# Routed experts' gate and up product on 32-wide column tiles, with ring slots freed in two parts

**Profiler page.** The page is one execution under the profiler, slowest core; times in us unless marked ns, Lnnn a source line. Parts: engine busy times, 40 slices in busy tenths (PEclk is TensorE's granted clock), DMA queues, the critical chain, the costliest instruction groups (busy, mean ns, idle before and its releaser), DMA issues.

```text
span 1325.5 us, 16791 instructions
## 1 busy us (share of the span) xinstructions
PE 1205.9 (91%) x5168; PEld 743.7 (56%) x5169; DVE 575.0 (43%) x1330; ACT 409.6 (31%) x591; POOL 501.6 (38%) x438
## 2 busy tenths in 40 slices
PE   5998977778999999899999998999998999999993
PEld 4776655556888785454545554555554455455541
DVE  5768776663333344543333333333333333333320
ACT  4334336553222331022222222222222222222220
POOL 5435321000232210155435555455554445454542
PEclk9999988998999999999989999999999999999997
DMA  5311220002222235479979899899998989899983
GB/s 184 110 65 63 72 72 1 1 1 90 93 96 64 64 146 230 152 251 325 321 266 321 310 322 314 283 325 331 338 328 287 319 302 331 291 335 320 324 297 90
DMA packets 56293, 279.52 MB, mean 211 GB/s; under 512 B 6554, under 2 KB 6682, under 8 KB 31258
## 3 DMA queue, kind: packets, MB, share of 16 engines
q1 hardware_dynamic: 44922, 243.17, 48.7%
q0 software_dynamic: 11328, 35.79, 12.2%
HBM read 257.57 MB, written 25.69 MB: 214 GB/s over the span
## 4 chain that ended last, share of the span: by engine, by line
PE 66%; DMA 15%; DVE 10%; issue 5%; SPq 1%; ACT 1%; POOL 1%; POOLq 0%; ACTq 0%
PE banks L1687 25%; DMA ring<-in_we_down 14%; PE banks L1525 5%; PE banks L1527 5%; PE banks L1526 5%; PE banks L1787 4%; PE banks L1789 3%; PE banks L1788 3%; PE banks L1496 3%; PE banks L1597 3%; PE banks L1580 2%; DVE w_low L452 2%; SPq L592 1%; DVE work L925 1%; DVE prob L983 1%
## 5 line engine op out<-in xcount | busy, mean ns | idle before, releaser
L1687 PE MATMUL banks<-ring,xT 128*96 128x512 f32 x1024 | 462.7, 606 | 24.0 <-DMA ring<-in_we_down 23.8
L1687 PEld LDWEIGHTS banks<-ring,xT 128*96 128x96 f32 x1024 | 166.6, 168 | 273.6 <-issue 245.9
L1439 POOL DMA_INDIRECT sum_rows<-pairs,work x64 | 136.9, 2139 | 119.7 <-issue 119.7
L452 POOL TENSOR_TENSOR down_low<-ring,down_high 128x1024 fp32r<-128x1024 f32 x63 | 175.5, 2786 | 0.0
L1525 PE MATMUL banks<-w_high,x_high 128*128 128x512 f32 x384 | 155.5, 405 | 9.9 <-DVE w_low L452 7.7
L1527 PE MATMUL banks<-w_high,x_low 128*128 128x512 f32 x384 | 152.3, 397 | 0.0
L1526 PE MATMUL banks<-w_low,x_high 128*128 128x512 f32 x384 | 152.0, 396 | 0.0
L794 ACT ACTIVATE xT<-banks 96x256 f32<-96x256 f32 (+1 forms) x68 | 25.9, 381 | 406.4 <-PE banks L1687 406.4
L1151 DVE TENSOR_TENSOR xT<-xT,banks 96x256 f32<-96x256 f32 (+1 forms) x68 | 28.4, 417 | 273.9 <-ACT xT L794 273.9
L452 POOL TENSOR_TENSOR w_low<-ring,w_high 128x512 fp32r<-128x512 f32 x44 | 67.1, 1548 | 194.1 <-ACT w_high L449 193.8
L1216 DVE TENSOR_TENSOR xT<-banks,small 128x384 f32<-128x384 f32 x128 | 65.4, 552 | 160.4 <-PE banks L1496 160.4
(11 more groups left out here) (173 smaller groups left out, 1458.1 us busy)
## 6 DMA issues: line engine op xcount, KB each, us to landing
ring<-in_we_gate SPq DMA_DIRECT2D x64, 1024.0 KB
ring<-in_we_up SPq DMA_DIRECT2D x64, 1024.0 KB
ring<-in_we_down SPq DMA_DIRECT2D x64, 1024.0 KB
ring<-in_w_in SPq DMA_DIRECT2D x10, 2048.0 KB, 9.2
ring<-in_w_out SPq DMA_DIRECT2D x2, 2048.0 KB, 9.8
xs<-in_x SPq DMA_DIRECT2D x4, 512.0 KB, 6.2
ring<-in_w_branch_b SPq DMA_DIRECT2D x2, 1024.0 KB, 5.2
xn_rows<-prob SPq DMA_DIRECT2D x4, 512.0 KB, 4.0
```

Of the source, the lines that this page charges most:

```text
L452: return eng.tensor_tensor(dst, src, high.bitcast(F32), ALU.subtract)
L1439: move_rows(ex, lambda rows: nc.gpsimd.indirect_dma_start(out=sum_rows[:, :], out_offset=bass.IndirectOffsetOnAxis(ap=dst_b[0:rows, ex.buf ...
L1687: ins = mm(bank(2)[0:m].rearrange("p (s f) -> p s f", s=2), lhs(k), w[:, :, k, :], start=(k == 0), stop=(k == K - 1))
```

**Starting point.**

| what | before |
|---|---|
| median of 3 runs (lowest to highest) | 1319.24 us (1312.49 to 1333.41) |
| the profiled execution, and its span | 1327.24 us, 1325.5 us |
| TensorE busy (share of the span) | 1205.9 us (91%) |
| VectorE, ScalarE, GpSimd busy | 575.0 us (43%), 409.6 us (31%), 501.6 us (38%) |
| mean granted TensorE clock | 0.972 of full speed |
| moved by DMA | 279.52 MB, mean 211 GB/s |
| chain that ended last, by engine | PE 66%, DMA 15%, DVE 10%, issue 5% |
| chain that ended last, by line | gate and up (L1687) 25%, DMA ring<-in_we_down 14% |

**Task.**

```python
h = h + merged @ w_out
xf = rms_norm(h, norm2_g)                                  # (512, 1024)
scores = sigmoid(xf @ w_router); top-8 experts of each token, weights w * 2.5
shared = (silu(xf @ ws_gate) * (xf @ ws_up)) @ ws_down
for e in range(64):                                        # tok: the tokens routed to e
    hb = silu(xf[tok] @ we_gate[e]) * (xf[tok] @ we_up[e]) # 1024 -> 256, twice
    out[tok] += w[tok, e] * (hb @ we_down[e])              # 256 -> 1024
```

**Modification.** Gate and up of a routed expert are computed in two shapes at once. The 96 tokens are cut into three strips of 32, each the stationary operand of a product with the first 192 columns of gate and of up (384 moving columns) that writes 32 partitions of bank 2: column tiles 0, 1 and 2. The other 64 columns of gate and of up are the stationary operand, 32 at a time, with the 96 tokens moving, in four products that write partitions 96 to 127 of the same bank: column tile 3. These come out already transposed, so only the first 192 hidden columns are transposed by TensorE, and silu and the product run on 128 x 192 elements. The hidden rows are stored in two pieces, from PSUM and from SBUF. The load of a slot's gate and up waits for `gu_done` instead of `down_done`, and its down part is loaded separately. The order of `place`, `one_hot` and `store_places` in a turn moves, the last expert uses the split down product as the others do, and in attention more scores are issued ahead of the turn of a unit's probabilities where the next unit is of kind A.

```diff
+STRIP = 32
+STRIPS = CAP // STRIP
+F_MAIN = FF * 3 // 4
...
+        def wait_gate_up(eng, ex):
+            s = expert_slot(ex)
+            eng.wait_ge(gu_loaded[s], 32 * (SHARED_IN[s] + ex.third + 1))
+
+        def wait_down(eng, ex):
+            s = expert_slot(ex)
+            eng.wait_ge(fd_loaded[s], 16 * (SHARED_IN[s] + ex.third + 1))
...
+            sp.wait_ge(gu_done, T)
+            expert_gate_up(Expert(2))
+            sp.wait_ge(down_done, T)
+            expert_down(Expert(2))
             store_stream(3)
-            load_expert(Expert(3), down_done, T + 1)
+
+            def refill(ex):
+                sp.wait_ge(gu_done, ex.n + (T - 2))
+                expert_gate_up(ex)
+                if ex.i is not None or ex.c > NSLOT:
+                    before = Expert(ex.c - 1, ex.i)
+                    sp.wait_ge(down_done, ex.n + (T - 3))
+                    expert_down(before)
+
+            refill(Expert(3))
             with sp.Fori(0, LOOPS) as i:
                 for j in range(3):
-                    ex = Expert(LOOP0 + j, i)
-                    load_expert(ex, down_done, ex.n + (T - 2))
+                    refill(Expert(LOOP0 + j, i))
             for c in range(LAST0, E):
-                load_expert(Expert(c), down_done, c + T - 2)
+                refill(Expert(c))
+            sp.wait_ge(down_done, E - 1 + (T - 2))
+            expert_down(Expert(E - 1))
...
+            def silu_packed(u):
+                act_e.wait_ge(gu_done, u + 1)
+                wait_for(act_e, hid_ready, u)
+                nc.scalar.activation(act_s[:, 0:F_MAIN], bank(2, F_MAIN), ACT.Silu).then_inc(silu_ready, 1)
...
+            def product_packed(ex):
+
+                v.wait_ge(silu_ready, ex.n + (T + 1))
+                wait_for(v, hidT_ready, ex.n + T)
+                nc.vector.tensor_tensor(h_s[:, 0:F_MAIN], act_s[:, 0:F_MAIN], bank(2, F_MAIN, F_MAIN), ALU.mult
+                                        ).then_inc(hid_ready, 1)
+
+            def store_hidT_packed(ex):
+
+                v.wait_ge(hid_turned, ex.n + (T + 1))
+                wait_for(v, down_done, ex.n + T)
+                main = bank(3, 2 * CAP)[0:CAP].rearrange("p (c q) -> p c q", q=CAP)
+                side = h_s[CAP:P, 0:F_MAIN].rearrange("p (c q) -> p c q", q=CAP)
+                nc.vector.tensor_copy(hid_high[0:CAP], main)
+                nc.vector.tensor_copy(hid_high[CAP:P], side).then_inc(hid_high_ready, 1)
+                v.wait_ge(hid_high_ready, ex.n + 1)
+                low_of(nc.vector, hid_low[0:CAP], main, hid_high[0:CAP])
+                low_of(nc.vector, hid_low[CAP:P], side, hid_high[CAP:P]).then_inc(hidT_ready, 1)
+
+            product_packed(Expert(0))
             store_places(Expert(3))
+            one_hot(Expert(AHEAD + 1))
...
-                store_hidT_parts(ex.next(-1))
+                store_hidT_packed(ex.next(-1))
                 split_down_low(nc.vector, v, ex.next(-1), 0, down_low_dve)
-                ahead = ex.i is not None or ex.c + AHEAD < E
-                if ahead:
-                    one_hot(ex.next(AHEAD))
+                if ex.i is not None or ex.c + AHEAD < E:
+                    store_places(ex.next(AHEAD))
                 slot_weight(ex)
-                product(ex.n + T)
-                if ahead:
-                    store_places(ex.next(AHEAD))
+                product_packed(ex)
+                if ex.i is not None or ex.c + AHEAD + 1 < E:
+                    one_hot(ex.next(AHEAD + 1))
...
-            store_hidT(T + E - 1)
+            store_hidT_packed(Expert(E - 1))
+            split_down_low(nc.vector, v, Expert(E - 1), 0, down_low_dve)
...
+            def scores_before(n):
+
+                taken = n + 1 if n + 1 < NU and UNITS[n + 1][0] == "A" else n
+                return min((FIRST[taken + 1] if taken + 1 < NU else len(SCORES)) + 2, len(SCORES))
...
-                    ahead = min(FIRST[n] + (3 if UNITS[n][0] == "B" else 4), len(SCORES))
-                    for s in range(scored, ahead):
+                    for s in range(scored, scores_before(n)):
                         score(s)
-                    scored = ahead
+                    scored = max(scored, scores_before(n))
...
+            def strip(x, q):
+                return x[q * STRIP:(q + 1) * STRIP]
+
             def expert_gate_up(ex):
-                wait_expert(pe, ex)
+
+                wait_gate_up(pe, ex)
                 pe.wait_ge(gT_ready, ex.n + 1)
-                gate_up(ex.n + T, lambda k: xgT[ex.buf][:, k, :], expert_slot(ex))
+                wait_for(pe, hid_ready, ex.n + T)
+                w, _ = ffn_parts(expert_slot(ex))
+                main, side = bank(2, 2 * F_MAIN).rearrange("p (s f) -> p s f", s=2), strip(bank(2), STRIPS)
+                for k in range(K):
+                    x = xgT[ex.buf][:, k, :]
+                    for q in range(STRIPS):
+                        mm(strip(main, q), x[:, q * STRIP:(q + 1) * STRIP], w[:, :, k, 0:F_MAIN],
+                           start=(k == 0), stop=(k == K - 1))
+                    for s in range(2):
+                        for c in range(2):
+                            part = 2 * s + c
+                            ins = mm(side[:, part * CAP:(part + 1) * CAP], w[:, s, k, F_MAIN + c:FF:2], x,
+                                     start=(k == 0 and part == 0), stop=(k == K - 1), skip_group_check=True)
+                ins.then_inc(gu_done, 1)
+
+            def turn_hidden_packed(ex):
+
+                pe.wait_ge(hid_ready, ex.n + (T + 1))
+                wait_for(pe, hidT_ready, ex.n + T)
+                for c in range(2):
+                    ins = turn_to(bank(3, CAP, c * CAP)[0:CAP], h_s[0:CAP, c:F_MAIN:2], ident[0:CAP, 0:CAP])
+                ins.then_inc(hid_turned, 1)
 
             def expert_down(ex):
+
                 if isinstance(ex.n, int) and ex.n == 0:
                     pe.wait_ge(shared_added, T)
                 else:
                     pe.wait_ge(y_scaled, ex.n)
-                if isinstance(ex.n, int) and ex.n == E - 1:
-                    down(ex.n + T, expert_slot(ex))
-                    return
                 pe.wait_ge(hidT_ready, ex.n + (T + 1))
                 pe.wait_ge(down_low_dve, ex.n + 1)
                 pe.wait_ge(down_low_pool, ex.n + 1)
                 for half in range(2):
                     dst, cols = bank(4 + half)[0:CAP], slice(half * HALF, (half + 1) * HALF)
                     for c in range(2):
-                        high, low = hid_high[:, c, 0:CAP], hid_low[:, c, 0:CAP]
-                        mm(dst, high, down_high[:, c, cols], start=(c == 0), stop=False)
-                        mm(dst, high, down_low[:, c, cols], start=False, stop=False)
-                        ins = mm(dst, low, down_high[:, c, cols], start=False, stop=(c == 1))
+                        mm(dst, hid_high[:, c, :], down_high[:, c, cols], start=(c == 0), stop=False)
+                        mm(dst, hid_high[:, c, :], down_low[:, c, cols], start=False, stop=False)
+                        ins = mm(dst, hid_low[:, c, :], down_high[:, c, cols], start=False, stop=(c == 1))
                 ins.then_inc(down_done, 1)
...
-                turn_hidden(ex.n + (T - 1))
+                turn_hidden_packed(ex.next(-1))
                 if isinstance(ex.n, int) and ex.n == 1:
                     place(Expert(AHEAD))
-                expert_gate_up(ex)
                 if ex.i is not None or ex.c + AHEAD < E:
                     place(ex.next(AHEAD))
+                expert_gate_up(ex)
                 expert_down(ex.next(-1))
```

More of the change, by code:

```diff
@@ L179, in build @@
             at("under_merged", T * D, F32)
-            down_high_t, down_low_t = (at(n, 2 * D) for n in ("down_high", "down_low"))
+            branch_high_t, branch_low_t = (at(n, 2 * D) for n in ("branch_high", "branch_low"))
             at("under_pairs_rest", NPAIR * S - 2 * T * D, F32)
@@ L219, in build @@
         branch_w = view(ring, K * HALF, 4, HALF)
-        branch_high, branch_low = view(down_high_t, 0, 4, HALF), view(down_low_t, 0, 4, HALF)
+        branch_high, branch_low = view(branch_high_t, 0, 4, HALF), view(branch_low_t, 0, 4, HALF)
         pairs = view(pairs_t, 0, NPAIR, S)
@@ L268, in build @@
         y_s = [view(pairs_t, i * D, D) for i in range(3)]
-        down_high, down_low = view(down_high_t, 0, 2, D), view(down_low_t, 0, 2, D)
-        hid_high, hid_low = view(hid_high_t, 0, 2, P), view(hid_low_t, 0, 2, P)
+        down_high, down_low = view(branch_high_t, 0, 2, D), view(branch_low_t, 0, 2, D)
+        hid_high, hid_low = view(hid_high_t, 0, 2, CAP), view(hid_low_t, 0, 2, CAP)
         junk1 = view(work_t, 0, D)
@@ L346, in build @@
         dst_copied = sem("row_index_copied")
-        ring_loaded = [sem(f"ring_loaded{i}") for i in range(NSLOT)]
+        gu_loaded = [sem(f"gate_up_loaded{i}") for i in range(NSLOT)]
+        fd_loaded = [sem(f"down_loaded{i}") for i in range(NSLOT)]
         ones_ready = sem("ones_ready")
```

(79 more changed lines are left out.)

**Effect.** Run time went down by 3.5%.

The kernel after takes 1276.4 us (median of 10 runs, 1272.4 to 1280.7) where the kernel before took 1326.8 us in the same comparison: a ratio of 0.965, 95% interval 0.962 to 0.968; the medians are 50 us apart. (Every ratio here is taken over the fast executions alone, while the medians are over all of them, and the kernel before has a few slower ones at a lower clock, so the two can differ a little.) The profiled execution took 1277.3 us, its span is 1275.5 us. TensorE is busy for 1093.4 us (86%) instead of 1205.9, VectorE for 660.1 (52%), ScalarE for 408.0 (32%), GpSimd for 524.6 (41%); 279.67 MB move at 219 GB/s, and the mean granted TensorE clock is 0.976 of full speed.

A forecast was written before the change was run, and what follows sets the result against it. The prediction took GpSimd's chain (10.7 us) and the transfers (10.8 us) to bound an expert, period near 10.9 us. 1319 - 50 (experts) - 4 (attention) + 1 (last split) = 1266 us, range 1235 to 1305.

The forecast's parts named there:

- 50 us were to come among the experts: Routed experts' stage: a period near 10.9 us instead of about 11.7, 0.8 us x 62 = 50 us gained.
- That column tiles of 32 run side by side: Experts' gate-up: four column tiles overlap, a step costs three quarters, 5.3 us instead of 7.1, perhaps 5.6 with side passes.
- The strongest way to the other side: Experts' gate-up: 14 short pairs a step do not overlap, period 14 to 15 us, about 1500 us; slower given 0.10.
- That TensorE would no longer be the limit, and a chain through GpSimd would: Routed experts: TensorE needs about 9.8 us, the chain through GpSimd 3.5 + 4.2 + 3.0 = 10.7 us an expert.
- That the transfers stand close behind at 10.8 us: Routed experts' loads: 11.7 x 0.92 = 10.8 us an expert with the DMA engines always busy.
- That attention gives 4 us: Attention: issuing scores earlier, ahead of seven grouped units, may gain 4 us.
- That the last expert's split costs 1 us: End of the experts' stage: the last expert's split down product loses about 1 us.

**Why the time was forecast right and its parts were not.**

The forecast was 1266 us (1235 to 1305) and the time 1276 us, so the sum held, but by luck. Its terms did not hold: 50 us were to come among the experts, 4 from attention, and 1 was to be lost at the end. The two traces show 31, about 27 and -8.

**The main cause.** Two parts of the change make all of the gain. With the new order of the attention scores alone the kernel took 1299 us where the kernel before took 1321 (22 us less by the medians, 16 by the ratio of 0.988; the stage shrank from 117.9 to 91.3 us). With the slots of the ring freed and awaited in two parts alone it took 1297 us (25 us less by the medians, 23 by the ratio of 0.982; the 63 turns of the experts shrank from 734.6 to 700.5 us). Both together, with gate and up in their old shape, took 1270 us where the kernel before took 1328: ratio 0.958 (0.949 to 0.966), against 0.965 (0.962 to 0.968) for the whole change. The column tiles, to which the forecast gave most of the gain, added nothing on top: the 63 turns take 699.9 us without them and 704.0 with them. They are not idle in themselves. With the slots freed whole they shorten the turns from 727.9 to 716.0 us, so the two parts take away some of the same time. The change in the order of small instructions of a turn (`place`, `one_hot`) was not tried apart from the tiles.

**That column tiles of 32 run side by side: right.** It was read from attention, where two tiles of 64 overlapped. In the trace after, three strips and the first of four side passes start within 0.02 us of each other, and the next seven passes follow 0.33 us later. One after the other, six strip passes of 384 columns (0.32 us each, by the 0.43 us of a 512-column pass) and eight of 96 columns (0.08 us) would take 2.6 us for a step; it takes 0.65 us, a factor of 4.0. The Trainium skill (TensorE: Matmul & The Clock Gate, "Why this matters for your kernels") tells of concurrent column tiles and gives 2.38 times for three tiles of 32. The trace agrees that they overlap, and its four tiles in plain float32 gain more, 4.0 times. The strongest way to the other side, tiles held up by the issue of 14 short passes (about 1500 us), did not occur.

**That TensorE would no longer be the limit, and a chain through GpSimd would: right, and mis-sized.** The chain is: scatter of one expert's result, GpSimd's low half of the next down weights, down product, scaling, next scatter. The forecast had a period of 10.7 us for that chain, and 10.9 for a turn. A turn measured 11.17. The term that was off is the stretch from a scatter's start to the end of GpSimd's low half: 4.2 us was read from a scatter of 1.85 us, when the median scatter takes 2.16 us before the change and 2.25 after. The median of that stretch over the turns of the trace was 4.5 us before the change already, and 4.6 after. One instance from the timeline was taken for the typical one. TensorE's busy time fell by 112 us (9 of them by the clock in attention), and its waits for GpSimd's half of the low weights rose from 1 to 107 us. With that half cut from 1024 to 512 columns the kernel with tiles fell to 1222 us, and the kernel without tiles stayed at 1268 against 1270 us: the chain sets the turn with the tiles, and TensorE without them. Both turns happen to be nearly equally long, 11.17 and 11.11 us, which is why the tiles are worth nothing here. Once the chain is shorter they are worth 46 us by these medians, 38 by the ratios of 0.927 and 0.956 (the two kernels ran on different chips).

**That the transfers stand close behind at 10.8 us: wrong.** The forecast multiplied the turn of 11.7 us by the DMA engines' busy share of 0.92, as if 10.8 us were what the loads need at full rate. After the change the share was 1.00 to 1.01 at 324 to 332 GB/s, yet with the shorter chain the same loads ran at 357 to 359 GB/s in turns of 10.31 us, with a share of 1.02. A share of 1.00 was not a full rate. With the slots freed whole and the tiles kept the share fell to 0.92 to 0.95, and 11 us were lost by the medians, 16 by the ratios. What the forecast missed is what the slots do by themselves. In the kernel before TensorE waited 24 us for the down weights ahead of gate and up and ran its passes 11 us longer in sum at a granted clock of 0.97 to 0.99; with the slots in two parts both are gone. That is a gain of the loads' timing and does not need a faster product. It has a price of about 5 us ahead of the first gate-up (559.1 us where the kernel before has 554.0), which does not appear with the tiles; why was not followed up.

**That attention gives 4 us: wrong by a factor of four to seven.** The 4 us had no wait behind them: the forecast counted seven places and allowed about half a microsecond for each. It is 16 to 22 us in the times with the new order alone, and 27 in the stage of the traces. The waits were in the trace before: VectorE stood 28.2 us in nine waits for scores that TensorE had not issued, and TensorE 28.5 us for VectorE's scaled probabilities. The timelines read as one loop: attention is worked off in units of two kinds, A and B, and the B unit behind each A unit had its scores only after the probabilities of an earlier unit were transposed and multiplied with the values. With the scores issued as soon as the A unit's maximum is out, VectorE's wait falls to 0.9 us and TensorE's to 8.5, and TensorE is granted full speed through the stage (0.91 before), which takes 9.0 us off its busy time. How much of the 27 us is the clock alone was not separated.

**That the last expert's split costs 1 us: wrong.** The end of the program is 8 us longer, nearly all of it ahead of or in the last two down products; no run took the split alone away. The last gate-up starts 45.1 us before the end with the whole change, 36.7 us without the tiles and with the plain last down product. TensorE sits idle for 7.84 us until GpSimd has scattered and made its half of the low weights, and then makes the last down product at half the clock (granted 0.50), 12 passes in 5.4 us. The clock had fallen in the down product before that one, after a wait of 2.43 us. In the middle of the loop that preparation hides behind the next expert's gate-up; at the end nothing is left to hide it.

So three errors (19 us too much gain among the experts, 23 us too little in attention, 7 us too little loss at the end) cancelled to 3 us, which is luck, and the remaining 7 us of the miss is that the kernel before ran at 1327 us in this comparison, not at the 1319 us from which the forecast began.

It is left open what would bound a turn below 10.3 us; in the 1222 us kernel each scatter waits for the landing of the one before (8.6 us, and 1.7 us to issue the next), and no run took that away. Loading fewer bytes was not tried either.

**What to carry to other kernels.**

A faster product is worth only the distance to the next loop, so follow the loop that closes through the other engines, with the median of each of its pieces and not with one turn, before giving the saving to the end. When a change has several parts, give each its own price from the waits that it removes: a total of waits in a stage (here 28 us for scores, 24 us for loads) is a better first guess than a fraction of a microsecond for each place. A split that hides its preparation behind the next item has nothing to hide behind at the last one. And parts that remove the same wait do not add up: try each with and without the other.

**What the runs showed of the hardware.**

- Four column tiles of 32 in plain float32 ran fully side by side, weight loads included: 14 passes in 0.65 us, 4.0 times faster than one after the other (2.6 us, by 0.43 us for a pass of 512 columns).
- The DMA engines' busy share read 1.01 at 332 GB/s and 1.02 at 357 GB/s in the same stretch of two kernels with the same loads. It was at 1.01 while GpSimd, not the loads, decided the pace: with GpSimd's part cut the turns fell from 11.17 to 10.31 us.
- At the end of the kernel after TensorE's passes fell from 0.23 to 0.43 us apart in the middle of a down product, 1 us after a wait of 2.43 us, and were still 0.43 us apart behind an idle stretch of 7.84 us (granted clock 0.50 there, the level of 1.2 GHz). With whole slots the down product ahead of an idle stretch of 7.85 us ran at 0.23 throughout, and the one behind it began at 0.43 and was back at 0.23 after 3 us.
